# A decoder block with 32 experts: up weights of twelve experts loaded in one transfer each, rows laid out by eights

**Trace summary.** How to read it: one execution, slowest core, us unless ns; L and a number is a source line. 1 busy time by engine, 2 the same in 40 slices (tenths; PEclk the granted TensorE clock), 3 DMA queues, 4 the chain that set the end, 5 groups by cost and what they waited for, 6 DMA issues and landing times.

```text
span 1149.2 us, 14066 instructions
## 1 busy us (share of the span) xinstructions
PE 1102.3 (96%) x5779; PEld 526.0 (46%) x5779; DVE 408.1 (36%) x702; ACT 235.5 (20%) x336; POOL 21.1 (2%) x34
## 2 busy tenths in 40 slices
PE   8999999999999999999999999999999999999997
PEld 8999998433333333333333333333333333333236
DVE  6899996322222222222211222222222222222237
ACT  6555464301001010011110010100000000000027
POOL 1200000000000000000000000000000000000011
PEclk9999999999999999999999999999999999999999
DMA  9984589899999999999999999999999999999991
GB/s 295 345 304 148 184 319 377 318 393 427 431 433 427 431 433 428 432 427 432 431 429 429 428 431 432 430 432 427 431 431 432 432 424 428 428 428 427 426 387 58
DMA packets 41399, 447.75 MB, mean 390 GB/s; under 512 B 3475, under 2 KB 3723, under 8 KB 21803
## 3 DMA queue, kind: packets, MB, share of 16 engines
q1 hardware_dynamic: 40356, 444.44, 93.1%
q0 software_dynamic: 672, 1.99, 0.7%
q10 hardware_dynamic: 327, 0.69, 0.2%
HBM read 446.05 MB, written 1.05 MB: 389 GB/s over the span
## 4 chain that ended last, share of the span: by engine, by line
PE 65%; DMA 31%; ACT 2%; SPq 1%; DVE 1%; issue 1%; DVEq 0%; ACTq 0%
PE ps L2042 21%; PE ps L2083 15%; DMA down_ring<-in_expert_w_down_dram 15%; DMA up_ring<-in_expert_w_up_dram 13%; PE ps L1768 6%; PE ps L2096 4%; PE ps L1778 3%; PE ps L1955 3%; DMA up_ring<-in_ple_gate_w_dram 2%; PE ps L1832 2%; PE ps L2201 2%; PE ps L1858 1%; ACT hT L980 1%; PE ps L1837 1%; PE ps L2071 1%; PE ps L2053 1%
## 5 line engine op out<-in xcount | busy, mean ns | idle before, releaser
L2042 PE MATMUL ps<-up_ring,hT 128*64 128x512 f32 x2040 | 449.2, 595 | 13.3 <-DMA up_ring<-in_expert_w_up_dram 12.7
L2042 PEld LDWEIGHTS ps<-up_ring,hT 128*64 128x64 f32 x2040 | 148.8, 137 | 304.5 <-issue 277.1
L2083 PE MATMUL ps<-down_ring,hT 128*64 128x512 f32 x992 | 231.6, 610 | 20.0 <-DMA down_ring<-in_expert_w_down_dram 13.1
L1514 DVE TENSOR_SCALAR extra<-ps 128x512 f32<-128x512 f32 x32 | 22.1, 691 | 510.1 <-PE ps L2053 510.1
L1500 DVE TENSOR_TENSOR x_sb<-x_sb,ps 128x1024 f32<-128x1024 f32 x64 | 78.1, 1221 | 180.1 <-PE ps L2096 173.6
L2083 PEld LDWEIGHTS ps<-down_ring,hT 128*64 128x64 f32 x992 | 68.3, 139 | 159.7 <-issue 140.1
L976 ACT ACTIVATE work<-ps 128x512 f32<-128x512 f32 x31 | 18.5, 596 | 384.5 <-PE ps L2053 384.5
L2096 PE MATMUL ps<-hT,extra 64*128 64x512 f32 x256 | 72.0, 640 | 0.8 <-DVE hT L1549 0.8
L1768 PE MATMUL ps<-h_hi,w_hi 128*128 128x256 f32 x288 | 70.2, 284 | 0.0
L1768 PE MATMUL ps<-h_lo,w_hi 128*128 128x256 f32 x288 | 69.9, 283 | 0.0
L774 ACT ACTIVATE w_hi<-up_ring 128x2048 fp32r<-128x2048 f32 x28 | 53.5, 1914 | 60.1 <-PE ps L1778 31.0
(11 more groups left out here) (315 smaller groups left out, 816.3 us busy)
## 6 DMA issues: line engine op xcount, KB each, us to landing
up_ring<-in_expert_w_up_dram SPq DMA_DIRECT2D x44, 4096.0 KB, 28.0
down_ring<-in_expert_w_down_dram SPq DMA_DIRECT2D x63, 2048.0 KB, 21.2
up_ring<-in_expert_w_up_dram SPq DMA_DIRECT2D x37, 2048.0 KB, 26.9
up_ring<-in_w_in_dram SPq DMA_DIRECT2D x21, 1024.0 KB, 7.3
up_ring<-in_branch_w_dram SPq DMA_DIRECT2D x6, 1024.0 KB, 5.1
up_ring<-in_expert_w_up_dram SPq DMA_DIRECT2D x5, 1024.0 KB, 10.6
up_ring<-in_w_out_dram SPq DMA_DIRECT2D x4, 1024.0 KB, 6.7
up_ring<-in_ple_gate_w_dram SPq DMA_DIRECT2D x4, 1024.0 KB, 25.4
```

The costliest lines, as they stand in the source:

```text
L2042: ins = nc.tensor.matmul(ps[64 * g:64 * g + 64, GLU + side, :], xe[:, j, k % 4, k // 4, :], gated_columns(w, side, g), start=(k == 0), sto ...
L2083: last = nc.tensor.matmul(ps[64 * g:64 * g + 64, Y, :], actT[:, r, c, :], down_units[:, c, D * r + 512 * g:D * r + 512 * (g + 1)], start=( ...
```

**Old kernel.**

| | us |
|---|---|
| median of three runs | 1150.79 |
| lowest, highest | 1150.56, 1151.40 |
| span of the profiled execution, first to last instruction | 1149.2 |
| TensorE matmuls busy in the span | 1102.3 (96%) |
| VectorE, ScalarE busy | 408.1, 235.5 |
| DMA queue q1, share of 16 engines' span | 93.1% |
| bytes read from HBM | 446.05 MB, 389 GB/s over the span |

**Reference program.**

```python
def moe_ffn(h, router_w, router_b, w_up, b_up, w_down, b_down):
    ...
    def run_block(args):
        tok_b, gate_b, e = args
        xb = hf[tok_b]
        gu = xb @ w_up[e] + b_up[e]
        x_glu, x_lin = jnp.split(gu, 2, axis=-1)
        ...
        act = x_glu * jax.nn.sigmoid(SWIGLU_ALPHA * x_glu) * (x_lin + 1.0)
        y = act @ w_down[e] + b_down[e]
        return y * gate_b[:, None]
```

**Patch.** The rows of all up weights are laid out by eights: partition p holds rows 8p to 8p + 7, so that an expert's 64 KB for one partition lie in one run in memory. Units, pairs and single rows keep their sizes and take their part of that run. Experts 8 to 15 and 22 to 25 (`WHOLE_UP`) are loaded by `load_up_all`, one transfer of 8 MB, which SP issues when all of expert q - 2's up weights are used. TensorE waits for it once, at c = 0. Experts 4 to 7 and 16 to 21 stay with pairs. On TensorE experts 0 to 21 are now written out, and one loop is left, over 22 to 25; the load of the overflow flag moves from behind expert 3 to behind expert 9.

```diff
+WHOLE_UP = [*range(8, EARLY_LOADS), *range(EARLY_LOADS + 6, N_EXP - 6)]
...
             def load_up(j, c, e):
-                rows = expert_w_up[0, bass.ds(e, 1)].rearrange("a (h p k r) n -> p (a h) k (r n)", p=P, k=2, r=UP_ROWS)
-                sp.dma_start(up_units[:, UP_UNITS * j + c, :], rows[:, c // 2, c % 2, :]
+                rows = expert_w_up[0, bass.ds(e, 1)].rearrange("a (p c r) n -> p (a c) (r n)", p=P, r=UP_ROWS)
+                sp.dma_start(up_units[:, UP_UNITS * j + c, :], rows[:, c, :]
...
             def load_up_pair(j, h, e):
-                rows = expert_w_up[0, bass.ds(e, 1)].rearrange("a (h p r) n -> p (a h) (r n)", p=P, r=2 * UP_ROWS)
+                rows = expert_w_up[0, bass.ds(e, 1)].rearrange("a (p h r) n -> p (a h) (r n)", p=P, r=2 * UP_ROWS)
...
+            def load_up_all(j, e):
+
+                first = UP_UNITS * j
+                rows = expert_w_up[0, bass.ds(e, 1)].rearrange("a (p r) n -> p a (r n)", p=P)
+                sp.dma_start(up_units[:, first:first + UP_UNITS, :].rearrange("p s b -> p (s b)"), rows[:, 0, :]
+                             ).then_inc(up_loaded[first], 16)
...
+            def refill_up_all(q, j, e):
+
+                sp.wait_ge(up_used, UP_UNITS * (q - 1))
+                load_up_all(j, e)
...
-            with sp.Fori(2, EARLY_LOADS // 2) as i:
+            with sp.Fori(2, WHOLE_UP[0] // 2) as i:
                 for j in range(2):
                     refill_up_pairs(2 * i + j, j, 2 * i + j)
+                    refill_down(2 * i + j - 1, 2 * i + j - 1)
+            with sp.Fori(WHOLE_UP[0] // 2, EARLY_LOADS // 2) as i:
+                for j in range(2):
+                    refill_up_all(2 * i + j, j, 2 * i + j)
                     refill_down(2 * i + j - 1, 2 * i + j - 1)
...
             with sp.Fori(EARLY_LOADS // 2 + 3, N_EXP // 2 - 3) as i:
                 for j in range(2):
-                    refill_up_pairs(2 * i + j, j, 2 * i + j)
+                    refill_up_all(2 * i + j, j, 2 * i + j)
                     refill_down(2 * i + j, 2 * i + j)
...
-            pool.dma_start(moe_gain[:, :].rearrange("p (h r) -> p h r", h=2),
-                           moe_norm[0].rearrange("(h p r) -> p h r", h=2, p=P)).then_inc(mats_loaded, 16)
+            pool.dma_start(moe_gain[:, :], moe_norm[0].rearrange("(p r) -> p r", p=P)).then_inc(mats_loaded, 16)
...
-                                     x_sb[:, a, :].rearrange("p (g n c r) -> p g c n r", g=2, c=2, n=P)[:, :, c],
+                                     x_sb[:, a, :].rearrange("p (n g c r) -> p g c n r", g=2, c=2, n=P)[:, :, c],
...
-                    elif c % 2 == 0:
-                        pe.wait_ge(up_loaded[UP_UNITS * j + c], 16 * turn + 16)
+                    elif c == 0:
+                        pe.wait_ge(up_loaded[UP_UNITS * j], 16 * turn + 16)
+                    elif c == 2 and not whole(q):
+                        pe.wait_ge(up_loaded[UP_UNITS * j + c], 16 * single_loads(q, 2, WHOLE_UP))
...
-            for q in range(EARLY_EXPERT + 2):
+            for q in range(PROJ_FIRST):
                 expert(q, q % 2, q // 2, first=q == 0)
             pe.wait_ge(flag_ready, 1)
             overflow = pe.value_load(flag[0:1, 0:1], min_val=0, max_val=1)
-            with pe.Fori(EARLY_EXPERT // 2 + 1, PROJ_FIRST // 2) as i:
-                for j in range(2):
-                    expert(2 * i + j, j, i)
             for part in range(PROJ_PARTS):
                 q = PROJ_FIRST + part
                 expert(q, q % 2, q // 2, part=part)
-            with pe.Fori((PROJ_FIRST + PROJ_PARTS) // 2, JOINED_UP.stop // 2) as i:
+            for q in range(PROJ_FIRST + PROJ_PARTS, EARLY_LOADS + 6):
+                expert(q, q % 2, q // 2)
+            with pe.Fori(EARLY_LOADS // 2 + 3, JOINED_UP.stop // 2) as i:
                 for j in range(2):
                     expert(2 * i + j, j, i)
```

More of the change, by code:

```diff
@@ L566, in _ @@
             load_down(0, 0)
-            early_rows = expert_w_up[0, EARLY_EXPERT].rearrange("(h p r) n -> p h r n", p=P, r=2 * UP_ROWS)
+            early_rows = expert_w_up[0, EARLY_EXPERT].rearrange("(p h r) n -> p h r n", p=P, r=2 * UP_ROWS)
             sp.dma_start(early_row, early_rows[:, 0, 0, :]).then_inc(single_rows_loaded, 16)
-            rows = expert_w_up[0, 0].rearrange("(h p r) n -> p h r n", p=P, r=2 * UP_ROWS)
+            rows = expert_w_up[0, 0].rearrange("(p h r) n -> p h r n", p=P, r=2 * UP_ROWS)
             for r in range(UP_ROWS):
@@ L600, in load_last_rows @@
                 c = UP_UNITS - 1
-                rows = expert_w_up[0, e].rearrange("(h p k r) n -> p h k r n", p=P, k=2, r=UP_ROWS)
+                rows = expert_w_up[0, e].rearrange("(p h k r) n -> p h k r n", p=P, k=2, r=UP_ROWS)
                 for r in range(UP_ROWS):
@@ L664, in _ @@
                             q = N_EXP * r + 2 * i + j
-                            refill_up_pairs(q, j, 2 * i + j)
+                            refill_up_all(q, j, 2 * i + j)
                             refill_down(q, 2 * i + j)
@@ L2003, in gated_columns, with whole @@
                 return w[:, D * side:D * (side + 1)].rearrange("p (n g r) -> p g n r", g=2, r=DOWN_ROWS)[:, g]
+            def whole(q):
+                return not isinstance(q, int) or q in WHOLE_UP
             def joined(q, loads):
```

**Outcome.** The kernel needs nearly the same time, 0.18% more.

The changed kernel takes **1153.01 us** (median of 21 runs, 1152.11 to 1155.35), the kernel before 1150.94 (21 runs, 1150.41 to 1152.01). The ratio is 1.0018, with a 95% interval of 1.0012 to 1.0024: 2.07 us slower (the interval is 1.4 to 2.8), where 1.5 was forecast. The profiled execution took 1152.19 us with a span of 1150.3, that of before 1149.2. Its span is only 1.1 longer, so single executions here differ by about as much as a term of the sum.

A forecast was written before the change was run, and what follows sets the result against it. The prediction took the saturated DMA queue to set the end. Terms -0.84 + 2.3 + 0 = +1.5 us took the span from 1149.2 to 1150.7; with 1.6 us to the median, 1152.2, 8 in 10 between 1149.8 and 1155.0.

The forecast's parts named there:

- What bounds the kernel: Experts' stretch: the DMA queue sets the end, 29.2 us per expert against TensorE's 26.87, down to the last gate weights.
- Joining, 0.84: Up loads of 12 experts: one boundary fewer in each, at 0.07 us, saves 0.84 us.
- The start-up time: Every DMA transfer: some 2.0 us charged on top of its bytes, making 12 transfers fewer worth 24 us.
- the rival: DMA queue: every transfer carries a start-up time that joining saves, 12 x 2.5 = 30 us, giving 1123; chance 3%.
- Twelve packets, 2.3: TensorE's written-out code: 12 more instruction packets on the DMA engines, 0.19 us each, add 2.3 us.
- The marks: Late landings in the expert list read as the price of packets: 1.48 us for 7 packets, 0.9 for 5.
- Experts 8 to 15, 0: SP's later issue of up(q): still 7.5 us ahead at expert 8, no hole in the queue, costing 0.
- A: Theory tested in the follow-ups: each instruction packet costs 0.19 us, each boundary gives 0.07; +1.7 us for `whole_8_15`.
- Experts 22 to 25, 0: TensorE waits for whole up weights, standing still 7 us at expert 22; later DMA waits swallow it, costing 0.
- The queue isn't starved either: At down(23), issued at 852.57 for a place at 865.99: 7 us later leaves 6.4.
- the rival's mechanism: From expert 26, TensorE doesn't catch up: 1.7 us per spell at 1.2 GHz beyond one, 1154.1 with two more; chance 10%.
- Layout and `normalise`, 0: `normalise` reading tokens with a 32-byte step: no change, bounds -1 and +4.7 us; units and pairs keep their bytes.

The follow-up runs named there:

- joined_in_loops: Kernel before with new layout, experts 14 to 25 joined within loops, up(q) ahead of down(q-1), up, down(q) order moved to experts 26 to 28: 1151.92 us.
- written_out: Kernel before with TensorE's experts 0 to 21 written out as in the change, loads, layout and waits as before: 1153.17 us.
- whole_8_15: Changed kernel with experts 22 to 25 loaded by pairs again, so only experts 8 to 15 joined: 1152.19 us.
- rows_by_eights: Kernel before with only the row layout of the up weights changed, `moe_gain` and `normalise` included: 1150.82 us.
- whole_22_25: Kernel before with new layout, experts 22 to 25 joined, TensorE's loops kept but the second split at expert 22: 1151.46 us.
- change_in_loops: Changed kernel with all 12 joined transfers, but TensorE's experts 4 to 7 and 16 to 21 back in loops: 1151.50 us.

**Why the prediction came out right.**

1. *What bounds the kernel.* Right: the gate's landing ends the chain in both, and it moved by 1.31 in the profiled execution, against 1.46 in the sum. At its last product TensorE waits only 0.84 us for what is made from the gate before and 0.80 after, so the reserve on that side is small. TensorE's share of 0.97 holds for the first stage of the earlier trace rows; in the second it is 0.94.
2. *Joining, 0.84.* Right, and the 64 KB run, which had no row, carries the step on. In `joined_in_loops` an expert takes 29.14 us and not 29.22, so one boundary is worth 0.07 to 0.08; with the down units joined too it is 29.065, two boundaries for 0.15. The change itself shows it between 514.70 and 572.96, two experts apart (29.13 each), although code is fetched there. The medians are too coarse for this: between `written_out` and `whole_8_15` they give 1.0 us for eight, where 0.56 was reckoned. The start-up time quoted from the Trainium skill, DMA: Bandwidth & Descriptors, section "Anatomy of one DMA", would have made the change 24 us faster. That section measures transfers issued by GpSimd, which the prediction left out; those here come from SyncE. In a queue that is never empty these runs show no such time, and the result excludes the rival.
3. *Twelve packets, 2.3.* Right in number (29 against 17), in place and in price: 2.2 in `written_out`. (The marks add up to 2.38 for 12, so the term should read 2.4.) Taking the mean of the marks, rather than 0 or 0.9 each, was the choice on which the sign hung. There is some luck in it, because a mark depends on which engine a packet meets: in `rows_by_eights`, with the same 17 packets, the same two stretches of the list take 1.47 and 0.07 us longer than reckoned, instead of 0.88 and 0.60. Their sum holds (1.54 against 1.48), the single marks don't.
4. *Experts 8 to 15, 0.* Right as far as it can be told: `whole_8_15` lies 0.5 under A, not over it, and up(8), issued at 389.29, has 7.4 us in hand, as reckoned.
5. *Experts 22 to 25, 0.* Right in kind for most executions, too easy in its terms, and wrong in one step: "The queue isn't starved either". It said "7 us later leaves 6.4", but down(23) was issued 9.0 us later, 4.9 were left, and the engines that run ahead of the slowest needed them. The wait was 8.43 and not 7, since up(22) landed 0.6 later and TensorE was there 0.7 earlier; the rest of the 9 is the slow clock behind it. What is left between sum and medians is 0.4 us in `whole_22_25`, 0.2 in `change_in_loops` (0.5 measured; six packets at 0.18 less 0.84 give 0.24), and 1.15 between `whole_8_15` and the change (0.87 measured, -0.28 reckoned). So 0.2 to 1.15, each uncertain by about 1.

   What a late start costs in one execution can be read from the landings of up(22) and up(25). Before they are 87.65 us apart, with two packets of code in between 88.24 (`written_out`) or 87.68 (`whole_8_15`). With two packets and the late start they are 88.09 in the change, 87.78 in `whole_22_25` and 89.30 in `change_in_loops`, each with three boundaries (0.2 us) fewer, and in the last the list loses still more behind up(25). So the late start costs at most some tenths in two profiled executions and over 2 us in the third. How often the bad case comes isn't known, and no run takes the hole away and leaves the late start.
6. *TensorE catches up.* Right: the last unit is still what it waits for, from a chain piece that ends at 1073.32. `joined_in_loops` shows the rival's mechanism at work in another order of the transfers, where the last up product ends 2.6 us later (1106.28 against 1103.67).
7. *Layout and `normalise`, 0.* Right: 1150.82 in the kernel with the layout alone.

The sum was 1.5, the median moved by 2.07. The 0.6 between would fit the hole of point 5, but it isn't resolved: 1.5 lies within the interval. The expectation for `joined_in_loops` was the miss of this study: it priced the queue and took TensorE's slack for given, which the prediction had treated as something to be checked for the change itself.

**What to carry over.**

When a saturated DMA queue sets the end, count what else the same engines must fetch: writing out a loop costs instruction packets, and here twelve of them ate more than twelve joined transfers gave. Joining transfers that already stand back to back gave 0.07 us each here, and coarser waits spend slack that the compute engine needs; it pays only where no new code and no new wait come with it. Keep bodies in loops up to the end of such a queue, and after moving an order, ask anew which of the two, queue or engine, arrives last.

**What the runs showed that was not expected.**

The stretch at 1.2 GHz isn't of one size, and the length of the wait ahead of it doesn't tell it. An up product of 64 matmuls takes 13.9 to 14.0 us at full clock. Behind 2.63 us of idleness expert 24 ran at full speed (13.96 us), behind 2.14 us expert 25 took 15.65, behind the 8.43 us at expert 22 the product took 15.50, in `whole_22_25` behind 8.23 us 16.07, and in `change_in_loops` behind 3.21 us 16.79. That is 0 to 2.9 us; the prediction had carried 1.7 us a time over from a shorter wait.

A hole in the queue can hide from the rows of a stage. From up(23) at 866.48 to up(25) at 925.43 the change took 58.95 us instead of 58.43, yet the row of the stage 665 to 945 says 1.00 and differs only in its rate, 427 instead of 430 GB/s: 280 us are too long to show it. A window of 7 us is too short, since a packet counts whole where it starts (1.13 in 838 to 845). What shows it is the number of engines with a packet in flight, moment by moment.
